# Pooling maps in a transfer of their own, a column block centred in PSUM, and new job orders

## The diff under test

The table's columns are reordered so that the four pooling maps stand last. They are loaded in a second transfer with its own semaphore (`maps_loaded`), queued after weights 8; the rest of the table now stands ahead of weights 6. The last 256 columns of the second row block are centred in place in PSUM and scaled from there. The job lists of all five engines are new.

```diff
 SYNC_ORDER
-    weights.5 weights.6 table weights.7 weights.8 weights.9 weights.10 weights.11 weights.12
-    weights.13 norm weights.14 ...
+    weights.5 table weights.6 weights.7 weights.8 maps weights.9 weights.10 weights.11 norm
+    weights.12 weights.13 ...
 TENSOR_ORDER
-    tile.a0.0 tile.a0.1 values scores.0.0 tile.a1.0 tile.a1.1 scores.0.1 tile.q2.0 differ
-    tile.q2.1 scores.1.0 scores.1.1 tile.q3.0 tile.q3.1 tile.u2.0 tile.u1.0 tile.u2.1 tile.u1.1
-    transpose.0 scores.2.0 ...
+    values tile.a0.0 tile.a0.1 scores.0.0 scores.0.1 tile.q2.0 tile.a1.0 scores.1.0 scores.1.1
+    tile.a1.1 differ tile.q2.1 tile.q3.0 tile.q3.1 tile.u2.0 tile.u2.1 transpose.0 scores.2.0
+    ...
 SCALAR_ORDER
-    split.5 take.v take.q0 split.6 take.k take.u3 take.a0 take.q1 split.7 values split.8
-    first_bias take.a1 split.9 split.10 split.11 take.q2 exp.0 rest_values split.12 split.13
-    take.q3 norm.0 ...
+    take.k split.5 take.v take.q0 split.6 take.q1 split.7 first_bias split.8 values take.u3 maps
+    split.9 split.10 take.a0 take.a1 exp.0 take.q2 rest_values split.11 norm.0 take.q3 split.12
+    ...
 VECTOR_ORDER
-    split.5 take.q0 take.k take.a0 constants take.q1 split.7 values pooled.3 bias.0.0 bias.0.1
-    ...
+    take.k split.5 take.q0 take.q1 split.7 constants bias.0.0 bias.0.1 merge.0 values split.9
+    ...
 GPSIMD_ORDER
-    differ split.6 window.3 split.8 split.11 ...
+    differ split.6 split.8 window.3 split.11 ...

-C_POOL = C_IDENT + P
-C_REST = C_POOL + GROUPS * P
-TABLE = C_REST + SUB
+C_REST = C_IDENT + P
+C_POOL = C_REST + SUB
+TABLE = C_POOL + GROUPS * P
...
             def load_table():
-                sp.dma_start(table_sb[:, :], table).then_inc(tables_loaded, 16)
+                sp.dma_start(table_sb[:, 0:C_POOL], table[:, 0:C_POOL]).then_inc(tables_loaded, 16)
+
+            def load_maps():
+                sp.dma_start(pool_w_sb, table[:, C_POOL:TABLE]).then_inc(maps_loaded, 16)
...
             def maps():
-                act.wait_ge(tables_loaded, 16)
+                act.wait_ge(maps_loaded, 16)
...
+            def row_part(b, cols):
+                if b == BLOCKS - 1 and cols == TAIL:
+                    return out_bank(1, 1, HALF // 2)[:, 0:HALF // 2]
+                return resid[:, b, cols]
+
             def centre(b, cols):
-
-                last_part = b == BLOCKS - 1 and cols == TAIL
-                of = out_bank(1, 1, HALF // 2)[:, 0:HALF // 2] if last_part else resid[:, b, cols]
-                stt(out=resid[:, b, cols], in0=of, scalar=mean_var[:, b, 0:1], in1=ln_g_sb[:, cols],
+                of = row_part(b, cols)
+                stt(out=of, in0=of, scalar=mean_var[:, b, 0:1], in1=ln_g_sb[:, cols],
                     op0=ALU.subtract, op1=ALU.mult).then_inc(centred, 1)

             def scale_offset(b, cols):
-                stt(out=resid[:, b, cols], in0=resid[:, b, cols], scalar=rstd[:, b:b + 1], in1=ln_b_sb[:, cols],
+                stt(out=resid[:, b, cols], in0=row_part(b, cols), scalar=rstd[:, b:b + 1], in1=ln_b_sb[:, cols],
                     op0=ALU.mult, op1=ALU.add).then_inc(row_done[b], 1)
```

More of the change, by code:

```diff
@@ L85 @@
 SYNC_ORDER = jobs("""
-    weights.5 weights.6 table weights.7 weights.8 weights.9 weights.10 weights.11 weights.12
-    weights.13 norm weights.14 weights.15 weights.16 weights.17 resid weights.18 weights.20
-    weights.19 weights.21 weights.22 weights.23 weights.24 weights.25
+    weights.5 table weights.6 weights.7 weights.8 maps weights.9 weights.10 weights.11 norm
+    weights.12 weights.13 weights.14 weights.15 weights.16 resid weights.17 weights.18
+    weights.20 weights.19 weights.22 weights.21 weights.23 weights.24 weights.25
@@ L97 @@
-    out.1.0 weigh.3 out.2.0 out.0.2 out.0.3 out.1.2 out.1.3 out.3.0 out.2.2 out.2.3 out.4.0
-    out.3.2 out.3.3 out.4.2 out.4.3
+    values tile.a0.0 tile.a0.1 scores.0.0 scores.0.1 tile.q2.0 tile.a1.0 scores.1.0 scores.1.1
+    tile.a1.1 differ tile.q2.1 tile.q3.0 tile.q3.1 tile.u2.0 tile.u2.1 transpose.0 scores.2.0
+    tile.u1.0 tile.u0.0 scores.2.1 tile.a2.0 tile.u1.1 tile.u0.1 transpose.1 scores.3.0
+    scores.3.1 tile.a2.1 weigh.0 tile.a3.0 tile.p3.0 tile.a3.1 tile.p3.1 linear.3 tile.p2.0
@@ L99 @@
+    tile.p2.1 linear.2 weigh.1 transpose.2 tile.p1.0 tile.p1.1 linear.1 tile.p0.0 tile.p0.1
+    out.0.1 linear.0 weigh.2 transpose.3 out.1.1 out.3.1 out.4.1 out.2.1 out.2.0 out.1.0 weigh.3
+    out.0.0 out.0.2 out.0.3 out.1.2 out.1.3 out.3.0 out.2.2 out.2.3 out.3.2 out.4.0 out.3.3
+    out.4.2 out.4.3
 """)
 SCALAR_ORDER = jobs("""
-    split.5 take.v take.q0 split.6 take.k take.u3 take.a0 take.q1 split.7 values split.8
-    first_bias take.a1 split.9 split.10 split.11 take.q2 exp.0 rest_values split.12 split.13
@@ new lines @@
+    split.9 split.10 take.a0 take.a1 exp.0 take.q2 rest_values split.11 norm.0 take.q3 split.12
+    pooled.3 take.u2 high.0 exp.1 split.13 norm.1 split.14 split.15 split.16 pooled.2 take.u1
+    take.u0 exp.2 tail high.1 take.a2 copy.0 split.17 norm.2 take.a3 split.18 take.p3 pooled.1
+    split.19 take.p2 gated.3 copy.1 high.2 exp.3 mix.0 take.p1 gated.2 split.20 pooled.0 norm.3
+    take.p0 gated.1 split.21 high.3 copy.2 mix.1 split.22 gated.0 split.23 split.24 split.25
+    copy.3 mix.2 mix.3
@@ L115 @@
-    gated.3 split.19 take.p1 rest_high.2 gated.2 pooled.0 low.2 gated.1 take.p0 sum.1 rest_low.2
-    gated.0 gate.1 split.20 split.21 low.3 sum.2 rest_high.3 rest_low.3 gate.2 split.22 split.23
-    sum.3 split.24 split.25 gate.3 tail
+    take.k split.5 take.q0 take.q1 split.7 constants bias.0.0 bias.0.1 merge.0 values split.9
+    max.0 take.a0 take.a1 split.10 total.0 take.q2 maps bias.1.0 pooled.3 rest_values bias.1.1
+    merge.1 max.1 split.12 take.q3 bias.2.0 total.1 rest_high.0 bias.2.1 merge.2 low.0 max.2
@@ L118 @@
+    pooled.2 rest_low.0 split.14 bias.3.0 split.16 total.2 bias.3.1 take.a2 sum.0 low.1 pooled.1
+    rest_high.1 take.a3 rest_low.1 merge.3 take.p3 gate.0 gated.3 split.18 max.3 take.p2 gated.2
+    low.2 sum.1 pooled.0 take.p1 rest_high.2 total.3 rest_low.2 gated.1 split.19 take.p0 gate.1
+    gated.0 split.20 split.21 sum.2 low.3 rest_high.3 rest_low.3 split.22 split.23 gate.2 tail
+    sum.3 split.24 split.25 gate.3
 """)
 GPSIMD_ORDER = jobs("""
-    differ split.6 window.3 split.8 split.11 split.13 pooled.3 window.2 window.1 split.15
@@ L121 @@
-    split.17 pooled.2 window.0 gated.3 pooled.1 gated.2 mix.0 pooled.0 gated.1 gated.0 mix.1
+    differ split.6 split.8 window.3 split.11 window.2 split.13 window.1 split.15 pooled.3
+    window.0 pooled.2 pooled.1 gated.3 split.17 mix.0 gated.2 pooled.0 gated.1 gated.0 mix.1
     mix.2 mix.3
@@ L248, in hybrid_layer @@
         tables_loaded = sem("tables_loaded")
+        maps_loaded = sem("maps_loaded")
         consts_loaded = sem("consts_loaded")
@@ L391, in load_resid @@
                 sp.dma_start(resid, x_rows).then_inc(resid_loaded, 16)
-            run = {"weights": load_w, "table": load_table, "norm": load_norm, "resid": load_resid}
+            run = {"weights": load_w, "table": load_table, "maps": load_maps, "norm": load_norm, "resid": load_resid}
             for name, args in SYNC_ORDER:
@@ L1171 @@
         "x_rows": x[c * T:(c + 1) * T].reshape(BLOCKS, P, D).transpose(1, 0, 2),
-        "table": np.concatenate([sinks, scale, mask[c], first[c], identity, maps, after], 1),
+        "table": np.concatenate([sinks, scale, mask[c], first[c], identity, after, maps], 1),
         "bias_consts": np.concatenate([rel_ext, onehot], 1),
```

## The computation

```
h = x @ w_in                                   # 1024 -> 2304 columns: u_pool, g_pool, q, k, v, g_attn
y_pool = multiscale_pool(u_pool, pool_w, pool_scale) * silu(g_pool)   # windows 2,4,8,16; one 128x128 map per group
y_attn = sliding_window_gqa(q, k, v, sinks, rel_bias) * silu(g_attn)  # window 128, 8 query heads, 2 kv heads
y = concatenate([y_pool, y_attn]) @ w_out
out = layer_norm(2**0.25 * x + y, ln_g, ln_b)
```

## The kernel as it stood

| What | Before |
|---|---|
| time, median of three | 107.42 us |
| time of the profiled execution | 106.81 us |
| its span, slowest core (cores 103.4 to 105.0) | 105.0 us |
| TensorE (PE) busy | 94.5 us, 90% |
| VectorE (DVE) / ScalarE (ACT) / GpSimd (POOL) busy | 80.5 / 64.5 / 47.9 us |
| PE, DVE, ACT busy from 26 to 33 us | 5.80, 5.76, 6.82 of 7.00 us |
| PE, DVE, ACT busy from 33 to 40 us | 7.00, 6.91, 6.02 of 7.00 us |
| PE, DVE, ACT busy from 40 to 48 us | 6.69, 5.12, 5.89 of 8.00 us |
| PE busy from 48 to 85 us, and from 98 to 105 us | 37.00 of 37.00, 0.65 of 7.00 us |
| one high split of a 128x1024 weight tile on ACT, mean | 1.05 us |
| one low split of it on DVE, mean | 1.27 us |
| one load of 512 KB of weights, issue to landing, median | 5.8 us |

### One profiled run, no edit

How to read it: one execution, slowest core, us unless ns; L and a number is a source line. 1 busy time by engine, 2 the same in 40 slices (tenths; PEclk the granted TensorE clock), 3 DMA queues, 4 the chain that set the end, 5 groups by cost and what they waited for, 6 DMA issues and landing times.

```text
span 105.0 us, 1863 instructions; the slowest of 8 cores (103.4 to 105.0 us)
## 1 busy us (share of the span) xinstructions
PE 94.5 (90%) x659; PEld 88.2 (84%) x659; DVE 80.5 (77%) x138; ACT 64.5 (61%) x143; POOL 47.9 (46%) x66
## 2 busy tenths in 40 slices
PE   4999999999869999977999999999999999999500
PEld 3577999999769999967999999999889888889500
DVE  1155977743599998649899998598899999598890
ACT  4125766807999969389999988976991471000020
POOL 4202004005999709249959999328705020241060
PEclk9999999999999999999999999999999999999995
DMA  3999999999743676999898853566006500000405
GB/s 20 223 272 309 332 298 342 275 255 261 300 126 117 192 179 172 270 287 275 268 365 281 261 187 97 183 195 194 19 0 178 228 0 0 0 0 0 198 13 188
DMA packets 5716, 19.32 MB, mean 184 GB/s; under 512 B 707, under 2 KB 1132, under 8 KB 5580
## 3 DMA queue, kind: packets, MB, share of 16 engines
q1 hardware_dynamic: 5472, 18.75, 58.4%
q0 software_dynamic: 192, 0.41, 1.9%
q10 hardware_dynamic: 44, 0.05, 0.8%
HBM read 18.15 MB, written 1.06 MB: 183 GB/s over the span
## 4 chain that ended last, share of the span: by engine, by line
PE 66%; ACT 12%; DMA 10%; DVE 7%; issue 2%; ACTq 0%; DVEq 0%
PE acc L423 31%; PE acc L565 6%; PE acc L566 6%; PE acc L564 6%; DMA w_stage<-weights 6%; PE v_ps L423 4%; ACT w_hi L610 4%; DMA head_stage<-head 4%; PE t_ps L515 2%; ACT k L610 2%; ACT q L610 2%; DVE head_stage L966 1%; DVE head_stage L970 1%; ACT v L610 1%; ACT probs L685 1%
## 5 line engine op out<-in xcount | busy, mean ns | idle before, releaser
L423 PE MATMUL acc<-x_hi,w_hi 128*128 128x256 f32 (+5 forms) x128 | 35.1, 292 | 0.2 <-ACT x_hi L610 0.2
L423 PE MATMUL acc<-x_hi,w_lo 128*128 128x256 f32 (+5 forms) x128 | 34.6, 288 | 0.0
L423 PE MATMUL acc<-x_lo,w_hi 128*128 128x256 f32 (+5 forms) x128 | 34.5, 287 | 0.0
L610 ACT ACTIVATE w_hi<-w_stage 128x1024 fp32r<-128x1024 f32 x21 | 21.5, 1050 | 6.6 <-DMA w_stage<-weights 6.6
L423 PEld LDWEIGHTS acc<-x_hi,w_hi 128*128 128x128 f32 x128 | 24.1, 193 | 0.9 <-ACT x_hi L610 0.9
L423 PEld LDWEIGHTS acc<-x_hi,w_lo 128*128 128x128 f32 x128 | 23.9, 191 | 0.0
L423 PEld LDWEIGHTS acc<-x_lo,w_hi 128*128 128x128 f32 x128 | 23.8, 190 | 0.0
L1050 POOL TENSOR_TENSOR w_lo<-w_stage,w_hi 128x256 fp32r<-128x256 f32 x24 | 19.6, 848 | 6.6 <-ACT w_hi L610 6.6
L783 DVE TENSOR_TENSOR w_lo<-w_stage,w_hi 128x1024 fp32r<-128x1024 f32 x15 | 18.8, 1272 | 1.7 <-ACT w_hi L610 1.5
L564 PE MATMUL acc<-w_hi,mix_hi 128*128 128x512 f32 (+1 forms) x32 | 11.8, 369 | 0.0
L565 PE MATMUL acc<-w_lo,mix_hi 128*128 128x512 f32 (+1 forms) x32 | 11.8, 368 | 0.0
(11 more groups left out here) (124 smaller groups left out, 205.6 us busy)
## 6 DMA issues: line engine op xcount, KB each, us to landing
w_stage<-weights SPq DMA_DIRECT2D x21, 512.0 KB, 5.8
head_stage<-head SPq DMA_DIRECT2D x7, 512.0 KB, 9.1
head_stage<-x_rows SPq DMA_DIRECT2D x1, 1024.0 KB, 10.2
head_stage<-head SPq DMA_DIRECT2D x2, 256.0 KB, 4.2
head_stage<-ln_g SPq DMA_DIRECT2D x1, 512.0 KB, 7.5
head_stage<-ln_b SPq DMA_DIRECT2D x1, 512.0 KB, 9.4
out<-head_stage SPq DMA_DIRECT2D x1, 512.0 KB, 2.6
table_sb<-table SPq DMA_DIRECT2D x1, 390.5 KB, 17.3
```

Source lines behind the costliest of these rows:

```text
L423: return mm(to, w[:, i % RING, k * P:(k + 1) * P], x[:, k, first:], start=start, stop=stop)
L610: copy = lambda o, i: nc.scalar.activation(o, i, ACT.Copy)
```

## Timing with the edit

New time over old: 1.0233, so slower.

The changed kernel takes 110.24 us (median of four runs: 109.07, 109.96, 110.52 and 119.05) against 107.37 us for the kernel before on the same chip. The ratio to the kernel before is 1.0233, with a 95% interval of 1.0127 to 1.0338: slower, though not surely by 2%. Some executions of a kernel, of the kernel before too, are slow (two or more cores at a mean granted clock of 0.81 to 0.87, as in the 119.05 us, or a time over 1.5% above the kernel's fastest), and every ratio here leaves them out.

The account below looks back on a forecast made before the run. TensorE, busy from 48 to 98 us without a gap, was taken to bound the kernel. The terms 1.4 - 1.3 + 0.6 - 0.2 summed to +0.5 us, giving 107.9 us, range 106.8 to 109.4.

Parts of the forecast that it names:

- plus 1.4 us: End of the head, ahead of a0: a0 starts 2.9 us later, some 2.6 us of TensorE idle instead of 1.2.
- minus 1.3: TensorE's second wait, for the first probabilities, should go: 1.3 us saved, most likely not all of it.
- plus 0.6 for new waits: Later loads: weights 9 asked for at 28.0 instead of 22.2 us, later loads hang on moved splits; 0.6 us added.
- minus 0.2 in the tail: Last scaling of 256 columns: about 0.45 us from PSUM instead of 0.64 beside GpSimd's work, 0.2 us saved.
- The step that moves most: End of the head: k's copy now precedes tile 5's split on ScalarE and VectorE, ready at 28.0 us; a0 starts 2.9 later.

## Afterwards

### Why the prediction missed the size

The kernel took 2.3% more time, about 109.9 us, where 107.9 was forecast as the sum of four terms: plus 1.4 us for a longer wait at the end of the head, minus 1.3 for a wait that goes, plus 0.6 for new waits, minus 0.2 in the tail. Slower was given a chance of 0.48, the largest of three, so the direction was forecast without much confidence. Two of the sizes failed, the wait priced without its clock and the new waits; the two gains were worth less than forecast.

**The step that moves most was read rightly.** The prediction said that the first streamed tile (a0) could start only after k's copy and the split of the weights of a0, with some 2.6 us of idle TensorE instead of 1.2. Measured: 2.1 to 2.2 us for v's copy, which stands behind both on ScalarE, on every core, and 0.4 us for the low split on seven of eight, so about 2.5 instead of 1.2. This order at the end of the head is the main cause of the slowdown. With the split put back ahead of k's copy, and a0 ahead of the transposes of v, the changed kernel took 1.0083 of the time before instead of 1.0233. And the kernel before, with only those three lists changed, took 109.93 us against 106.89 to 107.97; its TensorE needed on average over the cores 75.6 us instead of 72.6 from the head's end to its last matmul, as much as with the whole change (75.3).

**The first step that failed is the price in "plus 1.4 us".** It took the wait as a wait and nothing more. Behind it the granted clock of TensorE fell to half for about three microseconds on three of eight cores in the profiled run (0.50 where it was 1.00 before), and there the term was 2.9 instead of 1.4: of cores without any later wait, one with its clock kept needed 73.39 us from the head's end to the last matmul and one with its clock fallen 74.79, against 71.85 before. In the changed kernel with the transfer of the norm parameters put back behind weights 13, four cores that differ only in the clock repeat it: 73.3 and 73.6 us with the clock kept, 74.8 on both with it fallen. With the wait filled by matmuls whose results nobody reads, no core lost its clock there.

**The second is the 0.6 us for new waits.** In the profiled run they came to 2.2 us on core 7 and 2.4 us on core 5, the slowest two, whose clock had not fallen; on cores 0 and 4 there were none. They are waits for q3's low part (0.6 and 2.3 us) and for the low split that GpSimd makes of the last projection tile's weights, split 17 (up to 1.6 us). The first was reasoned rightly in kind, a late load, but the cause was another than the one named: 1 MB of norm parameters queued ahead of weights 12, which then took 8.1 to 11.7 us to land instead of 3.4 to 4.9, and the low split of weights 12 ahead of q3's low part in VectorE's list. With the norm parameters put back behind weights 13 that wait vanished from all cores, while the ratio, 1.0178, stayed within the uncertainty of 1.0233. The second belongs to the new lists of GpSimd. Moving split 17 ahead of the low part of pooled 3, a pooling result that TensorE multiplies next, made the kernel 7% slower than before, as TensorE then waited up to 3.3 us for it; no run of the changed kernel has the old list of GpSimd.

**The "minus 1.3 us" for the wait for the first probabilities held where it applied, and was worth less.** That wait is gone. But it was not a cost of every core: it was 1.3, 1.3 and 1.5 us on cores 1, 6 and 5, at most 0.5 us on two others, and absent on three. On core 3 the same transposes now wait 0.8 us for the low part of a piece of v (`v_rest`). The prediction had looked at one core, the slowest.

**The "minus 0.2 us" in the tail came true for the instruction and not for the time.** The last scaling took 0.48 us instead of 0.64. But SyncE, busy with the issue ahead, started the last transfer of the output at 4.23 to 4.24 us after TensorE's last matmul on every core of both kernels, so nothing was gained. The forecast had not asked what follows the scaling.

**How the terms add up.** Averaged over the eight cores, the time from the head's end to the last matmul grew by 2.7 us in the profiled runs. The waits and the clock name some 2.2 of it: plus 1.3 for the head's wait, minus 0.6 for the wait that went, plus 1.0 for new waits, and an estimated plus 0.5 for the clock (1.4 us on three of eight cores). The other 0.5 us isn't attributed. The metric is the time of the slowest core, though. Which of the two failed steps sets the slowest core differs from run to run, as far as can be seen. In the profiled one it was core 7, with new waits, its clock kept, and a head that ended 0.9 us later than that of the slowest core before. In the other two runs behind the ratio the slowest core had a mean granted clock of 0.966 and 0.970, like the three fallen cores of the profiled run (0.962 to 0.971, the other five 0.986 to 0.993), but these runs were not traced.

**What stays open.** The last 0.8% remained with the head's lists put back. There TensorE still waits 1.0 and 0.7 us instead of 1.2 at the head's end, up to 0.8 us for q's low part and up to 1.1 us for GpSimd's split 17; putting v's copy ahead of k's to take away the 1.0 us brought other waits, and the clock fell on six cores (1.0171). The table ahead of weights 6 and the maps' transfer of their own were not undone alone. Nor is it shown what the clock alone costs the whole kernel. With the wait filled no core lost its clock behind the head, and yet the ratio was 1.0217, not to be told from 1.0233; in the profiled run of that kernel three cores then waited 1.5 to 2.8 us for split 17, and one of them lost its clock there.

### What to carry to other kernels

In lists that each engine goes through in order, a job that waits holds up jobs that were ready: a split that ran in idle time (here ScalarE and VectorE idle for 4 us) became the longest chain when one waiting job was put ahead of it. Look in the timeline for what fills an idle stretch before moving anything to its front. Price a wait of TensorE of about two microseconds, or several smaller ones close together, as the wait plus the chance of a stretch at half clock behind it; here that was 1.4 us more. Read a wait on all cores before crediting it to the time, since the slowest core decides. Ask of a faster instruction at the end what waits for it: here the next engine was still busy with the issue ahead. And a job moved in one list has to be checked against what the other lists now want first: split 17, moved to stand behind split 15 again, came ahead of a job that TensorE's new list needed early.

### What the runs showed of the hardware

The clock does not answer every wait alike. Behind the same 2.1 + 0.4 us of idle TensorE, with one short burst of transposes between, it fell to 0.50 on 3, 5, 5 and 8 of the eight cores in four profiled kernels; behind waits of 1.2 us, or of 1.0 and 0.7 us five microseconds apart, on none; behind 0.4, 0.6 and 0.9 us within four microseconds on six. Single waits between busy stretches are not alike either. Behind one of 2.3 us at 50 us on core 5 of the changed kernel the clock stayed. In the kernel with split 17 ahead of pooled 3 it fell behind waits of 2.0, 3.1, 3.2 and 3.3 us and stayed behind 1.7, 2.5, 2.6 and 2.6 us; with the head's wait filled it fell behind one of 2.8 us on core 3. So a wait of 2.0 us was enough on one core and one of 2.6 us was not on another. Where it fell it stayed at half for about three microseconds, some while after TensorE was at work again: on core 1 of the changed kernel a0 began at 27.90 us at full clock, and fell to half only near 29. How cores in the same situation differ was not found out.

One load of 512 KB of weights took 3.4 to 4.9 us from issue to landing with 1 MB of norm parameters queued behind it, 8.1 to 11.7 us with that 1 MB queued just ahead of it, and 4.4 to 7.1 us with the 1 MB put behind again in the changed kernel.

The last scaling on VectorE, 256 columns, took 0.48 us with its first input in PSUM and 0.64 us with it in SBUF, with GpSimd's addition under way both times.
